# An encoder layer on eight cores: the order of its small steps is shifted, the work stays the same

### What does this kernel compute?

```python
h = rms_norm(x, norm1_g[l])
proj = h @ w_in[l]
aq, ak, av, bq, bk, bv, cq, ck, cv, ciq, cik, ciw = jnp.split(proj, SPLIT_POINTS, axis=-1)
...
# group A: a = softmax(first half) - lam * softmax(second half), then a @ v, then rms_norm
# group B: a window of two chunks with sinks;  group C: keys chosen by an indexer
dots = jnp.einsum('bqhd,bkd->bqhk', iqi, ik).astype(jnp.float32) * (IDX_DIM ** -0.5)
score = jnp.einsum('bqh,bqhk->bqk', iwi.astype(jnp.float32), jax.nn.relu(dots))
score = jnp.where(mask[None], score, -jnp.inf)
_, idx = lax.top_k(score, topk)          # topk = 128
...
x = x + o @ w_out[l]
h = rms_norm(x, norm2_g[l])
g, u = jnp.split(h @ w_up[l], 2, axis=-1)
g = causal_dwconv(g, conv_w[l], conv_b[l])
x = x + (jax.nn.gelu(g, approximate=False) * u) @ w_down[l]
```

### What does the change do?

Only positions in the table of steps are changed, and one limit. (1) `iqturn` stands 4.25 tiles later, `ikturn` 2.5, the turn of `ckv` 1.75, the eight `index` steps and the 16 `topk` rounds 1.25, `hide` 1.5, and `aq`'s squares, scale and turn 1; `INDEX_END`, from which a load may take the place that the indexer used, is 33 and not 32, so one load of a half tile waits for `pair_done` 33. (2) `cq`'s copy stands 1.5 tiles later, its squares 1, its scale 0.5 and its turn 0.25. (3) `probs` stands just ahead of tile 64 and not behind its first half, and so ahead of `bq1`'s copy. (4) Every `xhalf` stands a quarter of a tile sooner.

```diff
-INDEX_END, XQ_BEGIN, A_KEYS_END, C_END, C_SOFT_END, NAT_END, SOFT_END = 32, 37, 50, 62, 65, 54, 73
+INDEX_END, XQ_BEGIN, A_KEYS_END, C_END, C_SOFT_END, NAT_END, SOFT_END = 33, 37, 50, 62, 65, 54, 73
...
-    for name, norm, root, scale, turn, apart in (("ckv", 17, 18.5, 20, 23.5, 0.25), ("ak", 32, 33.75, 36, 38.25, 0.5), ("bkv", 40, 41.5, 44.5, 51.5, 1)):
+    for name, norm, root, scale, turn, apart in (("ckv", 17, 18.5, 20, 25.25, 0.25), ("ak", 32, 33.75, 36, 38.25, 0.5), ("bkv", 40, 41.5, 44.5, 51.5, 1)):
...
-    for name, norm, scale, turn in (("aq", 27.25, 28.25, 29.25), ("cq", 51.25, 53.25, 55), ("bq0", 58.5, 61, 63), ("bq1", 65.5, 66.75, 67.5)):
+    for name, norm, scale, turn in (("aq", 28.25, 29.25, 30.25), ("cq", 52.25, 53.75, 55.25), ("bq0", 58.5, 61, 63), ("bq1", 65.5, 66.75, 67.5)):
...
-            put(LAST_OF[b] + (1 if name == "bq1" else 1.75), ("evac", b))
+            put(LAST_OF[b] + {"cq": 3.25, "bq0": 1.75, "bq1": 1}[name], ("evac", b))
...
-    put(20, ("iqturn",))
-    put(22.25, ("ikturn",))
+    put(24.25, ("iqturn",))
+    put(24.75, ("ikturn",))
     for h in range(IDX_HEADS):
-        put(24.25 + 0.25 * h, ("index", h))
+        put(25.5 + 0.25 * h, ("index", h))
     for r in range(TOPK // 8):
-        put(26.5 + 0.3 * r, ("topk", r))
-    put(33, ("hide",))
+        put(27.75 + 0.3 * r, ("topk", r))
+    put(34.5, ("hide",))
...
-        put(at - 1, ("xhalf", k))
+        put(at - 1.25, ("xhalf", k))
         put(at + 0.5, ("mixedx", k))
-    put(XV_AT, ("probs",))
+    put(XV_AT - 0.01, ("probs",))
```

### Where does the old version spend its time?

One profiled execution on the slowest core, in us unless ns is written; L12 is line 12 of the kernel. 1 busy time (PEld: TensorE's weight loads), 2 busy tenths in 40 slices (PEclk: granted clock), 3 DMA queues, 4 the chain that ended last, 5 costly groups with the idle time before them and its releaser, 6 DMA issues.

```text
span 681.1 us, 7187 instructions; the slowest of 8 cores (673.6 to 681.1 us)
## 1 busy us (share of the span) xinstructions
PE 628.9 (92%) x2820; PEld 292.1 (43%) x2820; DVE 192.5 (28%) x416; ACT 167.2 (25%) x337; POOL 55.0 (8%) x86
## 2 busy tenths in 40 slices
PE   5999899999996989999999999999999999966666
PEld 4777678772235885223333333333333333311111
DVE  3765679736566611014011101110111011000000
ACT  5867532523234621001111110111011101000000
POOL 2000001163632000100000000000000000000000
PEclk9999899999998989999999999999999999999999
DMA  8999816499994559799999999999999999999993
GB/s 219 302 314 344 301 63 220 160 311 320 328 316 185 193 196 317 259 305 353 331 336 341 340 328 341 344 337 327 348 332 342 333 342 340 337 338 342 339 337 141
DMA packets 40619, 202.69 MB, mean 298 GB/s; under 512 B 4816, under 2 KB 11744, under 8 KB 21578
## 3 DMA queue, kind: packets, MB, share of 16 engines
q1 hardware_dynamic: 39882, 200.66, 87.6%
q0 software_dynamic: 704, 1.58, 1.2%
HBM read 201.65 MB, written 0.57 MB: 297 GB/s over the span
## 4 chain that ended last, share of the span: by engine, by line
PE 77%; DMA 14%; DVE 5%; ACT 2%; issue 1%; SPq 0%; ACTq 0%; DVEq 0%
PE bank L1529 22%; PE bank L1396 14%; DMA w_two<-in_w_down 13%; PE bank L1403 8%; PE bank L1381 7%; PE bank L1382 7%; PE bank L1383 6%; PE bank L1412 4%; PE bank L1695 2%; PE bank L1647 2%; DVE w_lo L1118 1%; PE bank L1437 1%; PE bank L1552 1%; DMA w_raw<-in_w_ckv 1%; ACT w_hi L866 1%
## 5 line engine op out<-in xcount | busy, mean ns | idle before, releaser
L1529 PE MATMUL bank<-w_two,x2T 128*66 128x512 f32 x288 | 126.7, 594 | 0.0
L1396 PE MATMUL bank<-w_two,gated 128*64 128x512 f32 x296 | 69.6, 601 | 22.5 <-DMA w_two<-in_w_down 22.5
L1352 DVE SCALAR_TENSOR_TENSOR conv<-bank,conv_par,conv 128x64 f32<-128x64 f32 x88 | 18.9, 278 | 217.2 <-ACT conv L1065 216.8
L1396 PE MATMUL bank<-w_two,x2T 128*64 128x512 f32 x328 | 77.3, 601 | 0.0
L1381 PE MATMUL bank<-w_hi,acts_hi 128*128 128x512 f32 (+2 forms) x192 | 73.8, 384 | 2.1 <-ACT natq L866 1.4
L1529 PEld LDWEIGHTS bank<-w_two,x2T 128*66 128x66 f32 x288 | 39.0, 138 | 85.1 <-issue 85.1
L1382 PE MATMUL bank<-w_lo,acts_hi 128*128 128x512 f32 (+2 forms) x192 | 72.3, 377 | 0.0
L1383 PE MATMUL bank<-w_hi,acts_lo 128*128 128x512 f32 (+2 forms) x192 | 71.8, 374 | 0.0
L1118 DVE TENSOR_TENSOR w_lo<-w_raw,w_hi 128x1024 fp32r<-128x1024 f32 (+1 forms) x40 | 45.3, 1146 | 16.1 <-ACT w_hi L866 16.0
L1396 PEld LDWEIGHTS bank<-w_two,gated 128*64 128x64 f32 x296 | 19.1, 136 | 71.5 <-DMA w_two<-in_w_down 38.3
L866 ACT ACTIVATE w_hi<-w_raw 128x1024 fp32r<-128x1024 f32 (+1 forms) x40 | 39.0, 992 | 27.9 <-PE bank L1383 26.2
(11 more groups left out here) (224 smaller groups left out, 634.7 us busy)
## 6 DMA issues: line engine op xcount, KB each, us to landing
w_two<-in_w_up SPq DMA_DIRECT2D x77, 1024.0 KB, 26.7
w_two<-in_w_down SPq DMA_DIRECT2D x37, 1024.0 KB, 30.2
w_raw<-in_w_in SPq DMA_DIRECT2D x32, 512.0 KB, 16.4
w_two<-in_w_out SPq DMA_DIRECT2D x15, 1024.0 KB, 17.9
w_two<-in_w_q SPq DMA_DIRECT2D x11, 1024.0 KB, 10.5
w_raw<-in_w_up SPq DMA_DIRECT2D x22, 512.0 KB, 25.6
w_two<-in_x_and_v SPq DMA_DIRECT2D x8, 1024.0 KB, 13.9
w_raw<-in_w_down SPq DMA_DIRECT2D x13, 512.0 KB, 31.4
```

The costliest lines, as they stand in the source:

```text
L1352: ins = v.scalar_tensor_tensor(conv[:, j, :], window, cp[:, tap:tap + 1], conv[:, j, :], ALU.mult, ALU.add)
L1396: ins = nc.tensor.matmul(bank[b][OWN * k:OWN * (k + 1), :], lhs(k), tile_of(i)[:, k, :], start=first, stop=last)
L1529: ins = nc.tensor.matmul(bank[b][0:ROWS, :], x2T[:, 2 * j + part, :], tile_of(i)[:, part, :], start=j == 0 and part == 0, stop=j == PAIRS ...
```

### How fast was the old version?

| Core 7, share of the span | PE | PEld | DVE | ACT | POOL |
|---|---|---|---|---|---|
| busy | 92% | 43% | 28% | 25% | 8% |

### What was predicted before the run?

PE bounds the kernel up to the up projection; transfers set the end but PE releases them, so gains before 262 us count fully. Terms sum to 5.5 us off the profiled 683.1; forecast 677.4 against the median 682.9, range 672.5 to 682.5.

### Faster or slower?

The kernel now needs 1.0% less time.

The changed kernel takes a median of 676.67 us in three executions (674.94 to 676.8), the kernel before on the same chip 683.51 in four (681.0 to 684.65). The ratio is 0.9897, 95% interval 0.9857 to 0.9937: faster by about 1%, 6.8 us between the medians, near the forecast of 677.4 and its gain of 5.5.

What follows compares the result with a forecast made beforehand.

Steps and rivals of the forecast that it cites:

- The search's end: Change 1 on VectorE: the search's last instruction, 126.53 in the trace, done at 133.6; sum 4 at 137.4, formerly 135.15.
- GpSimd's `hide` ... I count nothing: Change 1: `hide` comes behind the root, the first bias tables' masks some 4 us later; no cost counted.
- Minus 2.4: Change 1: PE's first transpose of `ak` at 147.4, 2.4 us later than before, after a wait of 3.4.
- Minus 0.7: Clock spell before the indexer's products, shifting the whole chain by 1.5 us; counted at an even chance.
- Minus 1.1: Clock spell behind the new wait of 3.4 us at the transposes of `ak`; counted at three in four.
- the bound of 5.4: Upper bound for the loss by change 1; the bounds were 2.4 to 5.4 us lost.
- Plus 1.6 of change 2: Softmax near 175 us: PE's wait of 1.63 us goes when `cq`'s copy stands behind it; bounds 0.9 and 1.6.
- Plus 3.0 minus 0.8 of change 3: Up to half 4: `probs_lo` and half 4 sooner, 3.0 us gained; half a spell charged for PE's idle time there.
- The collision: GpSimd's mask slows VectorE's sum of 66 numbers ahead of half 4; with it the gain is 3.0, without it 4.8.
- Plus 2.9, 0.8 and 2.2 of change 4: Waits gone at halves 10, 12, 14 (2.9 us) and 8 (0.8); 2.2 of 3.0 us back from spells at 237.2 and 250.9.
- rival (c): The transfers alone set the end; gains before 262 us vanish in the down projection's wait: 682.9 us, chance 0.05.
- Rival (a): The search hides as before and PE meets the key block's transposes ready: 673.0 us, chance 0.13.
- (b): The clock gives nothing back and both spells in the front come: 681.5 us, chance 0.20.

Runs made afterwards that it cites:

- e7: The changed kernel with GpSimd's `hide` put ahead of the key block's root; one execution, first transpose of `ak` at 148.0 us against 148.3.
- e1: The changed kernel with change 1 undone (changes 2, 3 and 4 stay); ratio to the kernel before 0.9857.
- e3: The kernel before with change 2 alone; one execution, first `xv` product at 207.7 us against 209.2.
- e5: The kernel before with change 3 alone; ratio to the kernel before 0.9971.
- e6: The kernel before with change 4 alone; ratio to the kernel before 0.9899.
- e9: The changed kernel with the last three search rounds put behind the key block's fourth sum, `hide` following; ratio to the kernel before 0.9842.
- e12: e8 with GpSimd's last mask ahead of `bq1`'s root, released by the split of the probabilities; ratio to the kernel before 0.9790.
- e8: e1 with the split of the probabilities one step earlier, ahead of ScalarE's copies for `mix` 1; 669.6 us, ratio to the kernel before 0.9827.
- e10: e8 with `bq1`'s copy one tile later, behind half 2; ratio to the kernel before 0.9840.

### Why the prediction came out, point by point

- **The search's end.** Forecast: last instruction done at 133.6, sum 4 at 137.4. Measured 133.8 and 137.6. Tile 24 started at 73.8 (forecast 74.0), behind idle times of 1.6 and 1.0 us (1.7 and 1.2). PE came at 144.08 (forecast 144.0) and waited 4.0 (3.4). The missing 0.6 is the step "GpSimd's `hide` ... I count nothing": it met the scalings of 3.56 us (2.93 in e7 and before).
- **Minus 2.4: mis-sized.** On core 7 it was 3.0 (148.06 against 145.05), in the median of the cores 3.8. I had taken the spell at 76.7 for something that the kernel has; only four of eight cores had it. A typical core so got back 0.8 by its loss and not 1.6.
- **Minus 0.7, a spell ahead of the index products.** On no core.
- **Minus 1.1, a spell behind the wait: mis-sized.** Every core had one there, and four had two. From `ak` turned to `xv` the changed kernel needs 61.5 us and e1 59.5 with no spell there, so they cost 2.0. With the 3.8 above, change 1 cost 5.8 and not 4.2: the place was right, the price too low, and even the bound of 5.4 did not hold.
- **Plus 1.6 of change 2:** 1.5 (e3).
- **Plus 3.0 minus 0.8 of change 3:** 2.0 at `xv` and 1.8 at up (e5); 2.8 at `xv`, if counted from `ak` turned. The 1.9 for `probs_lo` was exact. The collision came, on another victim: L1261 took 1.60 and not L1256. The wait ahead of half 4 was 0.7, not 2, and no spell followed it. Left out of the prediction was the wait for half 2 behind `bq1`'s copy, 1.3 us on the two cores of the changed kernel that had no spell just before it. Core 7, to set beside the earlier trace rows:

```profile
207.96 1.33 DVE L1265 TENSOR_TENSOR probs_lo<-mixed_a,probs_hi 128x528 fp32r<-128x528 f32 x2 [1.08 <-ACT probs_hi L866]
...
208.81 0.36 PE L1381 MATMUL bank<-probs_hi,x_hi 128*128 128x264 f32 x1 [1.91 <-DVE probs_lo L1265]
...
218.22 1.83 POOL L842 TENSOR_TENSOR bias_b<-bias_b,kmask_ac 66x768 f32<-66x768 f32 x1
218.60 1.60 DVE L1261 TENSOR_SCALAR soft_b<-soft_b,inv_sum 66x256 f32<-66x256 f32 x1
...
221.26 0.39 PE L1381 MATMUL bank<-probs_hi,x_hi 128*128 128x264 f32 x1 [0.67 <-DVE w_lo L1270]
```

- **Plus 2.9, 0.8 and 2.2 of change 4:** 5.9 forecast, 6.6 measured (e6). Behind 220 us no core of the changed kernel has a spell, where five had stood in the trace before. So all 3.0 of core 7 came back, not 2.2. But those five spells are 1.1 us for each of eight cores: 2.2 was again core 7's and not a typical core's. The waits of halves 8 to 14 were 3.8 us on every core (3.7 forecast), and all of it came back. What made up for the clock was not in the sum: the wait of 1.3 for half 2 went too, on all eight cores of e6 and on six of the changed kernel, for 0.4 to 0.8 of waiting at half 4; and in the changed kernel six spells fewer came around the first `xv` product. The Trainium skill's TensorE: Matmul & The Clock Gate (What's actually happening) has it that activity lifts the throttled clock: the trace agrees, with 1.00 in both stretches above, where no wait is left.
- **The transfers.** They did not eat the gain: the down projection took 109.9 and 110.6 us, and up began 5.8 sooner. So rival (c) is out. Rival (a) is out by the wait of 4.0; of (b) a part came, the spells in front, while the clock behind 220 us did come back.

The sum was 5.5, the mark at the up projection says 5.8. It is near in part by luck, for two errors of opposite sign hide in it. At `xv` my terms make 0.6 sooner (-4.2 + 1.6 + 3.2), measured 0.5 later; from there they make 4.9 (3.0 - 3.2 - 0.8 + 5.9), measured 6.6.

### What carries over to other kernels?

Count what stands behind a moved step on every engine, and look for the idle time in which it could stand for nothing: three search rounds cost 4 us ahead of a chain of sums and none beside the root behind it (e9). Of four edits in one change, measure each alone before keeping it: here one edit carries the gain and another gives nearly as much back (e1, e6). Take a term from the median of the cores, not from the slowest core's trace, where clock spells and the slower core of a pair pass for properties of the kernel.

### What did the runs show of the hardware?

In these traces GpSimd and VectorE hold each other up by operand, not by size. Slowed beside a GpSimd add: subtractions of two SBUF tiles (1.21 to 2.00 us in e7, 0.69 to 1.38 in e12), the scalings of the key block (2.93 to 3.56), and the small scaling of `soft_b` by a number per row (0.35 to 1.61). Not slowed: the copies with an operand in a bank (0.69 and 2.14 in e12). The Trainium skill's GPSIMD Engine Reference (Specifications) names shared SBUF interfaces, and contention with VectorE instructions in a 2-port perf mode or with two SBUF inputs; the trace agrees for the two-input subtractions and scalings, and in that the copies that read a bank are untouched. The scaling of `soft_b` has one tile and a number per row as inputs; in which mode it ran, no run here shows. It also goes the other way: `hide` takes 1.28 us before, 1.76 beside the scalings of the changed kernel, and in e9, where it starts ahead of them, 5.36 beside scalings of 2.49 and a sum of two SBUF tiles behind them.

A spell at 1.2 GHz came with the wait of 4.0 us, or just behind it, on all eight cores, and the wait of 0.2 in its place (e9) on none of four. The wait of 1.9 for `probs_lo` was followed by one on six of eight (changed kernel), one of 1.7 to 1.9 for half 2 on none of seven, and one of 2.4 in its place on the eighth (e12). Where one of 1.7 was followed by another of 0.7 some 7 us later (e8), four of eight had one there (two of the expectations say five).

Behind 262 us PE's time was nearly free. In e10 cores 4 to 7 ran the up projection at a clock of 0.95. Core 0 and core 4 (span 664.5 and 662.9 us), stretch by stretch, in the columns of the earlier trace rows:

```profile
core 0 of [0, 1, 2, 3, 4, 5, 6, 7], span 664.5 us
...
310.00:550.00 240.00, 240.00 (x795) 80.91 (x792) 21.68 (x92) 32.77 (x72) 0.00 (x0) 1.00 0.99 340
...
570.00:665.00 95.00, 73.62 (x290) 20.52 (x286) 2.88 (x5) 2.45 (x5) 0.00 (x0) 0.94 0.89 306
...
core 4 of [0, 1, 2, 3, 4, 5, 6, 7], span 662.9 us
...
310.00:550.00 240.00, 240.00 (x764) 79.79 (x765) 21.68 (x92) 32.74 (x72) 0.00 (x0) 0.95 0.99 339
...
570.00:665.00 95.00, 86.86 (x346) 26.82 (x342) 3.38 (x7) 2.87 (x6) 0.00 (x0) 0.89 0.89 305
```

Core 4 needed 263.1 us for the up projection and core 0 249.5. Core 4 then had the down projection done in 93.0 and not 107.5, and ended sooner. Both moved some 340 GB/s in the up projection, which fits loads that set the end; no run held the loads fixed to show it. Why one core of each pair is some 4 us slower in the down projection was not tested.
